# Samples' memory queries copied over the partitions by SyncE's queue instead of by TensorE products

## The chip, the cores and the metric

The kernel runs on one core of one Trainium2 chip. The metric is the time of one execution in microseconds (us). A core has five engines that run their own instruction streams and meet only at semaphores: TensorE (PE, matrix products; PEld is its weight load), VectorE (DVE), ScalarE (ACT), GpSimd (POOL) and SyncE (SP, which here only issues transfers). The on-chip memory has 128 partitions; TensorE's results go into eight banks of PSUM. Transfers issued by SP, ACT and POOL are carried out by 16 DMA engines.

## What is computed

One step of a one-layer hybrid decoder for a prompt of 256 tokens and for 8 samples of one token each. All 264 tokens are projected by the same weights; then come three branches (paged attention, memory cross-attention, RWKV-7), a merge, two layer norms and a mixture of 32 experts. The change touches the memory cross-attention of the 8 samples, each of which has its own cached keys and values:

```
def _mem_attend(q, mem_k, mem_v):
    s = jnp.einsum('bshd,bmhd->bhsm', q, mem_k) * MEM_SCALE
    p = jax.nn.softmax(s, axis=-1)
    return jnp.einsum('bhsm,bmhd->bshd', p, mem_v)

p = x @ w_in        # columns: [sb q|k|v, mem q, rwkv ..., gates]
o_mem = _mem_attend(q_mem.reshape(8, 1, 4, 128), cache_mem_k, cache_mem_v)
```

For the samples q has 8 rows of 512 numbers (4 heads of 128), and cache_mem_k holds 256 rows of 512 numbers for each sample.

## The kernel before

**Stages.** The kernel is written engine by engine, with the order of every stream fixed by hand. (1) The projection `x @ w_in` into `projT`/`pT` (features on partitions, 264 tokens on the free axis), beside the keys of the paged cache: 32 units K0 to K31, each of which DVE multiplies by the sample's query and sums (`page_scores`). (2) A stage of attention from about 187 to 346 us, in which PE multiplies the cached values V0 to V31 by their weights (`sample_values`), with pieces of the gate products and of the output products of the branches (`branches(first, last)`), the prompt's attention, the memory attention and the low-rank products of RWKV between them. (3) The RWKV chain. (4) Merge, layer norm and router. (5) The experts, from about 600 us to the end: 192 pieces of weights of 2048 KB each, eight slots.

**Pages.** A unit is four pages of 256 KB. SP fetches the first two (`first_half`), POOL the other two (`second_half`). Four units fit at a time, so the fetch of V12 waits for PE's use of V8, and so on. PE waits for both halves of a unit (`arrived`).

**The samples' memory scores.** `cached_scores(b)` on DVE multiplies the cached keys of sample b (128 partitions of 2 x 512 numbers) by the sample's query, which must stand on all partitions alike, and sums them by head. The keys come in two transfers of four samples: `("mK", 0)` and `("mK", 1)`, 4 x 512 KB each, in one slot of the ring. SP loads mK 0 after the first half of V11, once the gate weights are used there, and mK 1 after the first half of V25, once DVE has used mK 0. The query is spread over the partitions by PE: `memory_query(b)` calls `q_broadcast`, four products of a column of `pT`, repeated 128 times, with the identity matrix, into bank 0. All eight use bank 0, so `memory_query(b+1)` waits until DVE has done the product of `cached_scores(b)`.

**Order on PE around it.** Queries 0 and 1 stand before and after `branches(36, 40)`, 2 and 3 after V18 and after `low_rank("dec")`, 4 and 5 around `branches(56, 60)`, 6 and 7 among V28 to V31. Between queries 3 and 4 stands `over_heads("kn", ...)`, whose result ACT turns into a root and DVE needs to go on. Between 5 and 6 stands `over_heads("bon", ...)`, which waits for DVE. After query 7 come `sample_sum(7)` (waits for DVE's `keep_own(7)`) and the turning of the samples' scores.

**After it.** DVE signals `rw_clear` when the memory output of the samples has been turned (`mo_sT`); only then does POOL load the RWKV state (`state_in`), for which PE waits after 64 products of `branches(80, 112)`.

**memT and orow.** `memT` (2112 numbers on each partition) holds the turned prompt memory until the `mk` and `mv` products, and from `("o", 0, 0)` on, at about 318 us, the merged rows (`mergedT`). `orow` is a place of 512 numbers whose first 8 partitions take the samples' attention output later.

Of the kernel before, what the change touches and what calls it, by code (L numbers as in the profile page):

```python
# [17 lines left out]
ALU = mybir.AluOpType  # L18
# [81 lines left out]
def psum_plan():  # L100
# [25 lines left out]
        add(("vt", tt), 3 + tt)  # L126
    for tt in range(2):
        add(("mkt", tt), tt)
    for j in range(4):
        add(("shift_out", j), 2 + j)  # L130
    for g4 in range(4):
# [20 lines left out]
    for h in range(MH):  # L152
        add(("mz", h), 1)
        add(("mpT", h), 2)
    for b in range(NB):
        add(("mqb", b), 0)
    add("mzT", 1)
    add("so_sT", 2)
    add("mpTs", 4)
# [86 lines left out]
def build(nc, A, O):  # L246
# [4 lines left out]
    with ctx:  # L251
# [135 lines left out]
        gate_at = lambda dt: pT[:, (V0 if dt < 4 else K0 - 4) + dt, :]  # L387
        gates = pT[:, K0:K0 + KT, :]

        o_mem = [zs[:].rearrange("p b n h -> p (b n h)")[:, T * i:T * i + T] for i in range(3)]  # L390
        MU, DE0, AA0, KKp, KAp, RKp, GNG, GNB = 0, 14, 18, 22, 26, 30, 34, 38

# [60 lines left out]
        def freed_by(name):  # L453
            return free[G.where[name][0]]
# [20 lines left out]
        def load_columns(eng, name):  # L475

            if name[0] == "mkv":
                src, c0, w = mkv, 512 * name[1], 512
            else:
                c0 = 512 * name[1] if name[0] == "win" else GATE0 + 1024 * name[1] + 512 * name[2]  # L480
                src, w = win, min(512, GATE0 - c0) if name[0] == "win" else 512
            eng.dma_start(slot(name).rearrange("p (k n) -> p k n", k=KT)[:, :, 0:w], src[:, :, c0:c0 + w]).then_inc(
                landed[landed_count[name][0]], 16)
# [6 lines left out]
        def _(sp):  # L490
# [14 lines left out]
            def load_cache(name):  # L505

                src = mkc if name[0] == "mK" else mvc
                for b in range(4):
                    sp.dma_start(slot(name).rearrange("p (b m n) -> p b m n", b=4, m=2)[:, b], src[:, 4 * name[1] + b]).then_inc(
                        landed[IN_SLOT[name]], 16)  # L510

            def load_rows(name):

                src = wo[name[1]] if name[0] == "wo" else wout[:, 4 * name[1]:4 * name[1] + 4, :]
                sp.dma_start(slot(name).rearrange("p (k n) -> p k n", k=4), src).then_inc(landed[IN_SLOT[name]], 16)

            load_columns(sp, ("win", 0))
            load_columns(sp, ("win", 1))
            sp.wait_ge(sem("pages_in"), 16)
# [23 lines left out]
            for u in range(32):  # L543
                first_half(("V", u))
                if u == 11:
                    sp.wait_ge(*last_reader(("gate", 0, 0)))
                    load_cache(("mK", 0))
                elif u == 25:
                    sp.wait_ge(*last_reader(("mK", 0)))
                    load_cache(("mK", 1))  # L550
            sp.wait_ge(*last_reader(("gate", 0, 1)))
            load_rows(("wo", 0))
# [245 lines left out]
        def _(pe):  # L798
# [11 lines left out]
            def done(name, ins):  # L810
                ins.then_inc(full[G.where[name][0]], 1)
# [101 lines left out]
            for tt in range(2):  # L913
                b = start(("mkt", tt))
                for h in range(MH):
                    last = tr(b[:, h * P:h * P + P], mkT[:, h, tt * P:tt * P + P])
                done(("mkt", tt), last)
            for ft in range(24, FT):
                gone(pe, ("p", ft))
            pe.wait_ge(sem("shift_cut"), 1)  # L920
# [101 lines left out]
                    last = mm(b[:, 0:256], mvtok[:, mt, h * P:h * P + P], mpT[:, mt, :], mt == 0, mt == 1)  # L1022
                done(("mo", h), last)

            def memory_query(bq):

                q_broadcast(("mqb", bq), MQ0, NP_TOK + bq)

            def low_rank(nm):

                rows = {"dec": slice(0, 64), "aaa": slice(64, 128), "gr": slice(0, 128)}[nm]
# [60 lines left out]
            values(3)  # L1092
            memory_scores(0)
            sample_values(14)
            memory_query(0)
            branches(36, 40)
            sample_values(15)
            sample_sum(2)

            memory_query(1)  # L1100
            memory_turn(0)
            branches(40, 44)
            sample_values(16, 17)
# [1 line left out]
            branches(44, 48)  # L1105
            sample_values(18)
            memory_scores(1)
            memory_query(2)
            sample_values(19)
            low_rank("dec")  # L1110
            memory_query(3)
            sample_sum(3)

            sample_values(20)
# [12 lines left out]
            pe.wait_ge(sem("masks"), 7)  # L1127
            over_heads("kn", T1, "kk_sq")
            memory_turn(2)
            memory_query(4)  # L1130
            branches(56, 60)
            sample_values(24, 25)
            memory_values(2)
            memory_query(5)
            branches(60, 64)
            sample_values(26)
            memory_scores(3)
# [2 lines left out]

            over_heads("bon", T1, "rk_prod", early=6)
            memory_turn(3)
            memory_query(6)
            sample_values(28, 29)
            memory_values(3)
            memory_query(7)
            sample_values(30, 31)
            sample_sum(6)
            sample_sum(7)
# [513 lines left out]
        def _(act):  # L1663
# [47 lines left out]
                move(("vt", tt), vtok[0:rows, tt, :], lambda b: b[0:rows, :])  # L1711
            for tt in range(2):
                move(("mkt", tt), mktok[:, tt, :], lambda b: b[:, :])
            for j in range(4):
                w = min(512, RWT * P - 512 * j)
                move(("shift_out", j), shout[0:9, 512 * j:512 * j + w], lambda b: b[0:9, 0:w])
# [264 lines left out]
        def _(v):  # L1981
# [129 lines left out]
            def cached_scores(b_):  # L2111

                name = ("mK", b_ // 4)
                q = take(v, ("mqb", b_))
                arrived(v, name)
                k = slot(name).rearrange("p (b m f) -> p b m f", b=4, m=2)[:, b_ % 4]
                tt_(k, k, q[:, :].unsqueeze(1).to_broadcast([P, 2, W5]), ALU.mult).then_inc(freed_by(("mqb", b_)), 1)
                gone(v, ("mqb", b_))
                ins = v.tensor_reduce(zm[:, :, MH * b_:MH * b_ + MH], k.rearrange("p m (h d) -> p m h d", h=MH), AX.X, ALU.add)
                if b_ % 4 == 3:  # L2120
                    ins.then_inc(sem("mk_used"), 1)
                else:
                    link(ins)
# [548 lines left out]
```

## Time and profile before

| | |
|---|---|
| median of 3 runs | 1539.38 us (1537.9 to 1541.41) |
| the profiled execution | 1533.79 us, its span 1532.1 us |
| PE busy | 1468.7 us (96%) |
| DVE busy | 570.6 us (37%) |
| ACT busy | 265.8 us (17%) |
| POOL busy | 142.0 us (9%) |
| transfers | 534.30 MB, mean 349 GB/s |

All times in the rows are microseconds from the start of the span of the profiled execution, unless ns is said. Two things are not in the busy times. A matrix product's end is modelled, so PE at 96% is not PE at its peak. And an issue of a transfer by SP, ACT or POOL stands in the timeline with its short issue time; how long the transfer took is in the lines "DMA to landing". A wait is shown as idle time before an instruction, with the one that ended it behind the arrow; "issue" means that the profile shows nothing that it waited for.

### The profile page before, as it was taken

What the parts mean: (1) busy time and instruction counts of PE and PEld (TensorE: products, weight loads), DVE (VectorE), ACT (ScalarE), POOL (GpSimd) and SP (SyncE); (2) the same over time, 40 slices, a digit from 0 to 9 for tenths busy, and PEclk for the clock granted to TensorE, in tenths of its full rate; (3) what the DMA queues carried; (4) which work ended last, traced back from release to release, by engine and by line L of the source; (5) the groups of instructions that cost most, each with busy time, mean ns of one, the idle gap of its engine ahead of it and who ended that gap; (6) DMA issues with size and microseconds to landing.
All of it is one profiled execution on the core that took longest, in us unless ns stands there. A gap on an engine that the chain in (4) does not pass through costs nothing.

```text
span 1532.1 us, 22212 instructions
## 1 busy us (share of the span) xinstructions
PE 1468.7 (96%) x8378; PEld 746.8 (49%) x8378; DVE 570.6 (37%) x993; ACT 265.8 (17%) x534; POOL 142.0 (9%) x267
## 2 busy tenths in 40 slices
PE   7998999899999999999999999999999999999995
PEld 6887545457777754434434434434434434434431
DVE  2999857734445643311311311211211211211214
ACT  1110523232212111111111111111111111111102
POOL 5333232230210101000000000000000000000000
PEclk9999999999999999999999999999999999999998
DMA  9899998893211456999999999999999999999994
GB/s 346 323 366 340 349 351 285 323 305 137 54 57 56 148 245 237 421 428 428 428 430 428 428 429 428 430 428 428 428 428 430 428 429 428 428 430 427 428 427 182
DMA packets 67897, 534.30 MB, mean 349 GB/s; under 512 B 8587, under 2 KB 9686, under 8 KB 35062
## 3 DMA queue, kind: packets, MB, share of 16 engines
q1 hardware_dynamic: 48774, 471.52, 74.7%
q0 software_dynamic: 8656, 41.97, 7.7%
q10 hardware_dynamic: 10400, 19.92, 3.6%
q8 instruction: 42, 0.69, 0.2%
q14 instruction: 25, 0.20, 0.0%
HBM read 528.92 MB, written 4.46 MB: 348 GB/s over the span
## 4 chain that ended last, share of the span: by engine, by line
PE 76%; DVE 9%; issue 7%; DMA 6%; ACT 2%; POOL 0%; POOLq 0%; DVEq 0%; SPq 0%; ACTq 0%
PE bank L813 73%; DVE ring L2005 5%; PE bank L814 3%; DMA early<-in_w_gate_up 2%; DMA arena<-in_w_gate_up 2%; DMA arena<-in_state_rw_wkv 1%; DVE early L2011 1%; DVE arena L2369 0%; ACT memT L1941 0%; DMA arena<-in_x_sample 0%; DVE arena L2345 0%; DVE arena L2073 0%; DVE arena L2458 0%; ACT arena L1669 0%; DVE arena L2354 0%
## 5 line engine op out<-in xcount | busy, mean ns | idle before, releaser
L813 PE MATMUL bank<-arena 64*64 64x64 f32 (+9 forms) x2738 | 290.6, 312 | 6.8 <-ACT arena L1956 1.3
L813 PE MATMUL bank<-projT,ring 128*128 128x264 f32 x1056 | 257.3, 398 | 5.5 <-ACT projT L1669 2.8
L2570 DVE TENSOR_SCALAR arena<-bank 128x256 f32<-128x256 f32 x64 | 26.9, 421 | 629.3 <-PE bank L813 629.3
L813 PEld LDWEIGHTS bank<-arena 64*64 64x64 f32 (+5 forms) x2738 | 183.1, 155 | 128.1 <-issue 114.9
L813 PE MATMUL bank<-ring,projT 128*64 128x512 f32 x1024 | 229.7, 595 | 0.9 <-DMA ring<-in_w_gate_up 0.9
L813 PEld LDWEIGHTS bank<-projT,ring 128*128 128x128 f32 x1056 | 200.1, 194 | 47.4 <-issue 5.0
L813 PE MATMUL bank<-ring,memT 128*64 128x512 f32 (+2 forms) x640 | 168.5, 603 | 5.6 <-ACT memT L1941 4.5
L813 PEld LDWEIGHTS bank<-ring,projT 128*64 128x64 f32 x1024 | 70.6, 137 | 149.9 <-issue 147.3
L813 PE MATMUL bank<-projT 128*64 128x512 f32 (+1 forms) x544 | 118.3, 581 | 0.7 <-DMA projT<-in_w_gate_up 0.7
L1937 ACT ACTIVATE arena<-arena 128x256 f32<-128x256 f32 x64 | 26.7, 416 | 411.5 <-DVE arena L2570 411.5
L813 PEld LDWEIGHTS bank<-ring,memT 128*64 128x64 f32 (+2 forms) x640 | 51.7, 143 | 81.5 <-issue 70.6
L814 PEld LDWEIGHTS bank<-ident,arena 128*128 128x128 f32 (+3 forms) x386 | 48.8, 163 | 71.5 <-issue 63.6
L2005 DVE TENSOR_TENSOR ring<-ring,bank 128x2048 f32<-128x2048 f32 x32 | 72.9, 2278 | 18.3 <-PE bank L813 18.0
L814 PE MATMUL bank<-ident,arena 128*128 128x128 f32 (+3 forms) x386 | 67.1, 288 | 13.0 <-DMA arena<-in_x_sample 6.7
L813 PEld LDWEIGHTS bank<-projT 128*64 128x64 f32 (+1 forms) x544 | 38.3, 140 | 74.0 <-issue 72.3
L1669 ACT ACTIVATE arena<-bank 128x256 f32<-128x256 f32 (+9 forms) x97 | 42.7, 471 | 181.9 <-PE bank L813 115.6
L2011 DVE TENSOR_REDUCE early<-ring 128x32 f32<-128x2048 f32 x32 | 73.1, 2286 | 1.1
L813 PE MATMUL bank<-projT,memT 128*64 128x512 f32 x256 | 59.8, 598 | 3.9 <-ACT memT L1941 3.9
L813 PE MATMUL bank<-arena,projT 128*64 128x512 f32 (+1 forms) x272 | 62.2, 581 | 0.2 <-DMA arena<-in_w_gate_up 0.2
L2585 DVE TENSOR_TENSOR arena<-arena,bank 128x512 f32<-128x512 f32 x64 | 41.0, 681 | 56.7 <-PE bank L813 56.7
L1669 ACT ACTIVATE projT<-bank 128x264 f32<-128x264 f32 (+2 forms) x68 | 26.1, 383 | 207.3 <-PE bank L813 197.2
L813 PE MATMUL bank<-early,projT 128*64 128x512 f32 x256 | 57.7, 592 | 0.2 <-DMA early<-in_w_gate_up 0.2
(288 smaller groups left out, 1075.9 us busy)
## 6 DMA issues: line engine op xcount, KB each, us to landing
ring<-in_w_gate_up SPq DMA_DIRECT2D x64, 2048.0 KB, 20.8
projT<-in_w_gate_up SPq DMA_DIRECT2D x32, 2048.0 KB, 21.7
ring<-in_w_down SPq DMA_DIRECT2D x32, 2048.0 KB, 25.1
arena<-in_w_gate_up SPq DMA_DIRECT2D x16, 2048.0 KB, 21.0
projT<-in_w_down SPq DMA_DIRECT2D x16, 2048.0 KB, 23.8
early<-in_w_gate_up SPq DMA_DIRECT2D x16, 2048.0 KB, 22.6
ring<-in_cache_sb_k SPq DMA_DIRECT2D x64, 256.0 KB, 6.0
ring<-in_cache_sb_k POOLq DMA_DIRECT2D x64, 256.0 KB, 5.8
```

The lines of the kernel that those rows point to most:

```text
L813: mm = lambda out, l, r, first, last, **k: pe.matmul(out, l, r, start=first, stop=last, **k)
L814: tr = lambda out, src, rows=P: pe.transpose(out, src, ident[0:rows, 0:rows])
L1669: act.activation(dst, src_of(b), func, **k).then_inc(freed_by(name), 1)
L1937: act.activation(sg[u % 2], gb[u % 2], ACT.Sigmoid, scale=SWA).then_inc(sem("sg_ready"), 1)
L2005: prod_ = tt_(k, k, q[:, :].unsqueeze(1).to_broadcast([P, 4, W5]), ALU.mult)
L2011: v.tensor_reduce(zs[:, b_, 4 * j:4 * j + 4, :], k.rearrange("p n (h d) -> p n h d", h=SBH), AX.X, ALU.add).then_inc(sem("k_used"), 1)
L2570: ts(g_, chunk[:, 0:512:2], LIMIT, None, ALU.min).then_inc(sem("g_ready"), 1)
L2585: tt_(yacc[:, tt, c], yacc[:, tt, c], bank[b][:, :], ALU.add).then_inc(sem("scatter_added"), 1)
```

## The change

The 32 products of the eight `memory_query` calls and their eight uses of bank 0 are taken out. Instead PE turns the four feature tiles of the samples' memory queries once, early (`mq_rows`, after `mkt`), into 8 rows of 512 numbers in bank 0, and ACT moves them to `orow`. SP then copies row b over all 128 partitions into a quarter of `memT` (512 numbers on each partition), by one transfer for each sample, whose source is the one partition b of `orow`, read 128 times. The copies of samples 0 to 3 are issued after the first half of V11 and ahead of the wait for mK 0's slot, those of samples 4 to 7 after the first half of V25, behind the wait for DVE's use of mK 0 and ahead of mK 1. DVE waits for the copy's semaphore instead of for bank 0, and multiplies by the copy in `memT`.

```diff
@@ psum_plan
+    add("mq_rows", 0)
...
-    for b in range(NB):
-        add(("mqb", b), 0)
@@ build
+        query_rows = memT[:].rearrange("p k t -> p (k t)")
+        query_bc = [query_rows[:, W5 * i:W5 * i + W5] for i in range(4)]
@@ SP
+            def load_queries(b0):
+
+                for i in range(4):
+                    sp.dma_start(query_bc[i], orow[b0 + i:b0 + i + 1, :].unsqueeze(1).to_broadcast([1, P, W5])
+                                 ).then_inc(sem(f"query{i}_in"), 16)
...
             for u in range(32):
                 first_half(("V", u))
                 if u == 11:
+                    gone(sp, "mq_rows")
+                    load_queries(0)
                     sp.wait_ge(*last_reader(("gate", 0, 0)))
                     load_cache(("mK", 0))
                 elif u == 25:
                     sp.wait_ge(*last_reader(("mK", 0)))
+                    load_queries(4)
                     load_cache(("mK", 1))
@@ PE
+            for ft in range(MQ0, MQ0 + 4):
+                gone(pe, ("p", ft))
+            b = start("mq_rows")
+            for t in range(4):
+                last = tr(b[0:NB, t * P:t * P + P], pT[:, MQ0 + t, NP_TOK:T])
+            done("mq_rows", last)
...
-            def memory_query(bq):
-
-                q_broadcast(("mqb", bq), MQ0, NP_TOK + bq)
...
-            memory_query(0)      (and the seven other calls)
@@ ACT
+            move("mq_rows", orow[0:NB, :], lambda b: b[0:NB, :])
@@ DVE, cached_scores
-                q = take(v, ("mqb", b_))
+                v.wait_ge(sem(f"query{b_ % 4}_in"), 16 * (b_ // 4 + 1))
+                q = query_bc[b_ % 4]
...
-                tt_(k, k, q[:, :].unsqueeze(1).to_broadcast([P, 2, W5]), ALU.mult).then_inc(freed_by(("mqb", b_)), 1)
-                gone(v, ("mqb", b_))
+                link(tt_(k, k, q.unsqueeze(1).to_broadcast([P, 2, W5]), ALU.mult))
```

## Rows read from the trace of the kernel before

**Rows 1.** The page: its span, and the last chain's share by engine.

```profile
span 1532.1 us, 22212 instructions
...
PE 76%; DVE 9%; issue 7%; DMA 6%; ACT 2%; POOL 0%; POOLq 0%; DVEq 0%; SPq 0%; ACTq 0%
```

**Rows 2.** Timeline of PE after 187 us: start, duration, instruction, count, [idle before <-releaser].

```profile
187.91 3.73 PE L813 MATMUL bank<-projT,ring 128*128 128x264 f32 x8 [2.24 <-ACT projT L1669]
...
192.57 2.05 PE L813 MATMUL bank<-projT,ring 128*128 128x264 f32 x8
```

**Rows 3.** Timeline of PE: queries 0 and 3, each with what follows it.

```profile
232.30 1.16 PE L813 MATMUL bank<-ident,projT 128*128 128x128 f32 x8
233.29 1.95 PE L813 MATMUL bank<-projT,ring 128*128 128x264 f32 x8
...
253.71 1.16 PE L813 MATMUL bank<-ident,projT 128*128 128x128 f32 x8
254.80 0.60 PE L813 MATMUL bank<-arena,pick 128*8 128x512 f32 x1
```

**Rows 4.** Timeline of PE: the products of V12.

```profile
226.64 1.06 PE L813 MATMUL bank<-ring,early 128*32 128x512 f32 x8 [0.49 <-issue]
```

**Rows 5.** Timeline of SP's issues: V0 to V11, mK 0, mK 1.

```profile
168.77 41.61 SPq L469 DMA_DIRECT2D ring<-in_cache_sb_v  x24
211.65 3.33 SPq L509 DMA_DIRECT2D ring<-in_cache_mem_k  x4
...
264.12 3.43 SPq L509 DMA_DIRECT2D ring<-in_cache_mem_k  x4
```

**Rows 6.** L469, L509: pages of V; V12's last from 217.0; mK 1's last two.

```profile
DMA to landing us min/median/max: 2.8/5.2/9.6
...
DMA to landing us min/median/max: 9.6/9.6/9.6
...
L509 SPq DMA_DIRECT2D ring<-in_cache_mem_k x2: 574/609/644, 266.3 to 267.0; - x2
...
DMA to landing us min/median/max: 7.0/8.2/9.4
```

**Rows 7.** Busy time by stretch: experts' loads, state out, gate biases in.

```profile
core 0: us, PE busy (x) PEld busy (x) DVE busy (x) ACT busy (x) POOL busy (x), PEclk, DMA share, GB/s
651.00:689.00 38.00, 37.53 (x170) 12.02 (x170) 6.96 (x14) 5.04 (x9) 0.00 (x0) 1.00 1.00 427
...
388.00:394.00 6.00, 5.43 (x96) 4.69 (x96) 4.44 (x16) 0.99 (x2) 0.00 (x0) 0.89 0.97 146
...
591.00:592.00 1.00, 0.47 (x3) 0.17 (x3) 0.82 (x3) 0.38 (x1) 0.31 (x1) 1.00 1.00 193
```

**Rows 8.** Timeline of DVE: cached_scores(3)'s end, kn's reader, cached_scores(4), an all-SBUF product.

```profile
262.87 1.22 DVE L2119 TENSOR_REDUCE arena<-ring 128x8 f32<-128x1024 f32 x1
...
276.30 1.80 DVE L2210 RECIPROCAL arena<-arena 128x264 f32<-128x264 f32 x1
278.02 1.16 DVE L2117 TENSOR_TENSOR ring<-ring,bank 128x1024 f32<-128x1024 f32 x1
...
331.56 1.22 DVE L2258 TENSOR_TENSOR arena<-arena 128x1024 f32<-128x1024 f32 x1
```

**Rows 9.** Timeline of PE: the first kn product, and sample_sum(7).

```profile
271.46 1.16 PE L813 MATMUL bank<-arena,blk 128*128 128x264 f32 x4
...
311.55 1.03 PE L813 MATMUL bank<-arena,pick 128*8 128x512 f32 x2 [0.59 <-DVEq L2109]
```

**Rows 10.** Timeline of PE and ACT: the nearest operations to the two added ones.

```profile
175.82 0.71 PE L814 MATMUL bank<-ident,early 128*9 128x128 f32 x5
...
183.26 0.63 ACT L1676 ACTIVATE arena<-arena 128x512 f32<-128x512 f32 x1 [1.08 <-DVE arena L2022]
...
312.62 0.59 ACT L1669 ACTIVATE arena<-bank 8x512 f32<-8x512 f32 x1 [2.62 <-PE bank L813]
```

**Rows 11.** SP's waits from 500 us on; the state's load (L721), issue to landing.

```profile
SPq L582 <- PE bank L813: 893.0, 187, 47.3
...
DMA to landing us min/median/max: 15.5/15.5/15.5
```

More of the change, by code:

```diff
@@ L1094, in _ @@
             sample_values(14)
-            memory_query(0)
             branches(36, 40)
@@ L1098, in _ @@
             sample_sum(2)
-            memory_query(1)
             memory_turn(0)
@@ L1107, in _ @@
             memory_scores(1)
-            memory_query(2)
             sample_values(19)
             low_rank("dec")
-            memory_query(3)
             sample_sum(3)
@@ L1129, in _ @@
             memory_turn(2)
-            memory_query(4)
             branches(56, 60)
@@ L1133, in _ @@
             memory_values(2)
-            memory_query(5)
             branches(60, 64)
@@ L1142, in _ @@
             memory_turn(3)
-            memory_query(6)
             sample_values(28, 29)
             memory_values(3)
-            memory_query(7)
             sample_values(30, 31)
```

## The prediction

> **What bounds the kernel now.** I read the page first: the span is 1532.1 us and the chain that ended last runs through PE for 76% of it [rows 1]. The busy time by stretch then splits the kernel. In the experts' stage, the last 930 us, the DMA engines are at a share of 1.00 and move 427 GB/s (the first of [rows 7]), while each load is issued when PE has freed a slot: SP waits 893.0 us for PE there [rows 11]. So the length of that stage is set by a stream of transfers, and its start by PE: whatever moves PE's arrival at the experts moves the end by as much. The same holds for what lies between: the RWKV state's load takes 15.5 us from its issue [rows 11], is issued behind the samples' memory output, and PE has 64 products beside it, so an earlier or later arrival passes through.
>
> The stage to look at is therefore 187 to 346 us. The PE timeline there has hardly a gap from 187.91 us to the first kn product at 271.46 us [rows 2, 9]; PE bounds it. One short gap matters: V12's products start at 226.64 us after 0.49 us of idle "issue" [rows 4]. V12's last page by SP was issued at 217.0 and landed 9.6 us later, at 226.6 [rows 6]. That is the gap's cause, and it says that SP's queue has no slack at V12: mK 0's four transfers, issued from 211.65 [rows 5], stand in front of it.
>
> From 276.30 us DVE is busy almost without a break until PE's `sample_sum(7)` at 311.55, which waits for DVE [rows 8, 9]. So the second part, from the answer to kn on, is bound by DVE. And `cached_scores(4)` at 278.02 [rows 8] needs mK 1, whose last piece was issued at 267.0 and landed 9.4 us later, at 276.4 [rows 5, 6]: slack of 1.6 us.
>
> **What is removed.** Query 0 holds PE for 233.29 - 232.30 = 0.99 us, query 3 for 1.09 us [rows 3]; queries 1 and 2 lie between (four in all, about 4.1 us). These stand in front of kn, in the part that PE bounds, so 4.1 us come off PE's way to kn, 2.0 of them (queries 0 and 1) ahead of DVE's `memory_max(1)`, from which DVE runs to `cached_scores(3)`. Queries 4 to 7 stand in the part bound by DVE: they bring nothing, PE waits for `keep_own(7)` a little longer [rows 9].
>
> **What is added early.** Four transposes of 8 columns on PE (the nearest, 128 x 9, cost 0.71 us for 5 records [rows 10], so about 1 us) and one move of 8 x 512 on ACT, 0.59 us [rows 10]. Both lie around 176 us. ACT has 1.08 us of idle before it goes on at 183.26, waiting for DVE [rows 10], and PE has 2.24 us before 187.91 [rows 2]. Cover enough: 0. Without that cover it would be 1.6 us.
>
> **DVE.** The product reads a partner in SBUF instead of PSUM: 1.22 us for an all-SBUF product of this size against 1.16 to 1.22 [rows 8]. 0. Its new wait, for the copy, is in front of the wait for mK on the same engine; it costs only what the copies cost.
>
> **The eight copies.** This is what decides. Each issues 256 KB (0.262 MB) of writes on SP's queue. What they pass: mK 0 and the SP halves of V12 to V15 are behind copies 0 to 3; mK 1 and the SP halves of V26 and V27 behind copies 4 to 7. The issues themselves cost SP about 0.85 us each by mK's rows (3.4 us for 4 [rows 5]), part of it inside the 1.3 us between 210.38 and 211.65 in which SP waits for the slot anyway. The trace before has no transfer that reads one partition 128 times, so I bound the price. Lower end: it runs like the experts' loads, at 427 GB/s [rows 7], 0.61 us a copy. Now the other rows: the state's output reads 64 partitions, and with the DMA engines 0.97 busy it moves 146 GB/s; the gate biases go to 32 partitions at a time, and at a share of 1.00 they move 193 [rows 7]. The first of the two has pieces of 256 B at its far end, which may account for part; the second has whole rows of 4096 B. Both say that a transfer with few partitions on its SBUF side is slow even with all 16 engines in it: they wait for each other at one side. A copy here has a single source partition, the narrowest there can be. I take for it one DMA engine's share of the full rate, 427 / 16 = 26.7 GB/s: 0.262 MB / 26.7 = 9.8 us a copy, 39.2 us for four. It is far from the row of 427 and in line with the direction of the two narrow ones. Upper end: if the read goes no better than the state's output did beside the 427 spread over 64 partitions (146 / 8 = 18.3 GB/s for each eighth of them), 14.3 us a copy, 57.2 for four.
>
> The Trainium skill has the mechanism (SBUF — State Buffer, section "Door 1: The DMA port swizzle"): the bandwidth of a DMA goes by how many of 16 SBUF ports its partitions reach, 27.2 GB/s each, and partitions 0 to 3 lie on one port, 4 to 7 on another. By it a copy would be 9.6 us, an estimate from that figure, nearly the value above, and against this change. The trace agrees for 32 partitions (193 GB/s, where eight ports would allow 218); for one partition no row shows it. A second page (DMA: Bandwidth & Descriptors, "How many engines (k)") says that the number of engines follows the slowest dimension that is not 1, so that this copy, 128 rows on both sides, would use all 16.
>
> **The first four copies.** SP's queue has drained of V11's pages at about 213: its last issue was at 210 [rows 5], a median page lands 5.2 us after issue and the quickest 2.8, of which 0.6 is its own data, so 2.2 is fixed latency [rows 6]; 210 + 5.2 - 2.2 = 213.0. Then 39.2 of copies, then mK 0 and V12's half by SP, 2.1 + 0.5 MB at 427 GB/s = 6.1, then 2.2: V12 is there at 260.5 instead of 226.6, 33.9 us later. PE stands still for them; after a stop it runs at half clock for a while: at 187.91 eight products took 3.73 us instead of 2.05 [rows 2], 1.7 us. Together 35.6 us. V13 to V15 follow at 1.2 us each, faster than PE uses them. Less 2.0 for queries 0 and 1, `cached_scores(3)` ends 33.6 us later, at 264.1 + 33.6 = 297.7 [rows 8].
>
> **The last four.** SP issues them then. 1 us for V25's last page, 39.2 of copies, 4.9 for mK 1 (2.1 MB), 2.2 of latency: mK 1 is there at 345.0, where `cached_scores(4)` began at 278.0. The delay is 67.0 us. PE's other 2.1 us (queries 2 and 3) are lost in it. Behind it DVE's chain is as long as before, and all later stages follow unchanged.
>
> Sum on the profiled execution: 1533.8 + 67.0 = 1600.8 us. The median of the runs lies 5.6 us above that execution, so 1539.4 + 67.0 = 1606.4 us. I forecast 1606.
>
> **Rivals.**
> - *The copies are slower or less slow than one engine's share.* With 14.3 us a copy, the two groups give +53.6 - 2.0 and then, by the same steps, +102.9: 1642 us. With two engines' share (53.4 GB/s, 4.9 us a copy) V12 is there at 240.9, +14.3 + 1.7 - 2.0 = +14.0 at `cached_scores(3)`, and mK 1 at 278.1 + 1 + 19.6 + 7.1 = 305.8: +27.8, 1567 us. For: nothing but the distance between the narrow rows. Against: 193 GB/s lies close to half of the full rate, an even step.
> - *The copies are as quick as wide transfers.* Then four of them are 1.05 MB / 427 = 2.5 us in front of V12, which has no slack: +2.4, and +0.4 at `cached_scores(3)`; mK 1 lands 2.5 later on top, at 279.3, against 278.0 needed: +1.3, 1540.7 us (0 to +4). PE's gain is eaten by the wait for a load. For: the two narrow rows have their narrow side elsewhere (output's far side, input's near side), and a repeated read may be served differently. Against: the same rows.
> - *The other side: faster.* Mechanism: the copies cost the queue nothing, since the stretch ahead of V12 isn't full for all 16 engines and reads inside SBUF leave HBM's side alone. Then PE reaches kn 4.1 us earlier, and mK 1, issued 2.0 earlier, lands at 274.4, so `cached_scores(4)` starts at 274.4: -3.6 us, 1535.8 us. It decides from the point where four copies cost less than about 0.5 us of queue time, a rate above that of any row.
> - *The products are gone, but it brings nothing:* for queries 4 to 7 that is already in the sum.
>
> **Chances.** One engine's share 0.62; the dearer copy 0.08; the cheaper one 0.10; quick copies 0.13; the gain 0.07. The range takes the first three, 0.80: from 1560 (cheap copies, with a little less) to 1645 us. What this kernel's measurement can tell from no change is about 0.2%, 3.1 us. Faster by more: 0.06 (most of the last case). Within: 0.01 of that and 0.09 of the quick copies, 0.10. Slower: 0.84.
>
> **What would show it.** In the profile of the changed kernel: a time from issue to landing of about 10, 20, 30 and 40 us for the four copies of each group; a stretch from 213 to 252 us in which the DMA share is high and the GB/s low; PE idle by some 34 us ahead of V12's products; DVE idle by about 35 us (345.0 less 278.0 + 35.6 - 4.1) ahead of L2117 for sample 4; no change in the experts' rate. If the copies land in 3 to 6 us, the quick-copy case holds, and the waits at V12 and `cached_scores(4)` must be looked at. The prediction is wrong most of all if a partition can be read by several DMA engines at once at their full rate.

## The result

The changed kernel takes 1615.78 us (median of 4 runs, 1611.23 to 1620.76), the kernel before on the same chips 1538.64 us, 77.1 us more: 5.0% by the medians; the ratio of the runs is put at 1.0521 (95% interval 1.0491 to 1.0552). The forecast was 1606, +67 on the median.

| | before | after |
|---|---|---|
| profiled execution, its span | 1533.79, 1532.1 us | 1620.29, 1618.5 us |
| PE busy | 1468.7 us (96%) | 1472.6 us (91%) |
| DVE busy | 570.6 us | 571.4 us |

The busy times are level (PE has fewer products, but runs a part of the others at half clock), so the 77 us are waiting. The last chain's share by engine shows where (answering [rows 1]): SPq, SP's issuing, had 0% of the chain and has 5% now.

```profile
PE 76%; DMA 9%; SPq 5%; DVE 4%; issue 3%; ACT 2%; POOL 0%; DVEq 0%; POOLq 0%; ACTq 0%
```

The waits of the changed kernel (engine, tile, line, what it waited for: us in all, times, longest) name the two places. In this kernel.py L823 is PE's product, L2123 the product in `cached_scores`, L470 a page, L510 a piece of mK, L521 a copy.

```profile
PE bank L823 <- DMA ring<-in_cache_sb_v: 73.4, 2, 37.7
...
DVE ring L2123 <- DMA ring<-in_cache_mem_k: 38.2, 1, 38.2
```

PE's timeline has them as V12 (answering [rows 4]) and V26, with kn between (answering [rows 9]), DVE's as `cached_scores(4)` (answering [rows 8]).

```profile
224.67 0.88 PE L823 MATMUL bank<-arena 128*64 128x256 f32 x8 [1.19 <-DVE arena L2085]
...
268.01 1.94 PE L823 MATMUL bank<-ring,early 128*32 128x512 f32 x8 [37.73 <-DMA ring<-in_cache_sb_v]
...
312.89 1.16 PE L823 MATMUL bank<-arena,blk 128*128 128x264 f32 x4
...
358.99 1.93 PE L823 MATMUL bank<-ring,early 128*32 128x512 f32 x8 [35.64 <-DMA ring<-in_cache_sb_v]
```

```profile
357.76 1.23 DVE L2123 TENSOR_TENSOR ring<-ring,memT 128x1024 f32<-128x1024 f32 x1 [38.22 <-DMA ring<-in_cache_mem_k]
```

V12 starts at 268.01 where it started at 226.64, and `cached_scores(4)` at 357.76 instead of 278.02. The timeline of SP's issues (start, duration; answering [rows 5]) and the copies' times to landing, first group, show why:

```profile
214.62 18.73 SPq L521 DMA_DIRECT2D memT<-arena  x4
233.39 21.25 SPq L510 DMA_DIRECT2D ring<-in_cache_mem_k  x4
...
306.65 18.91 SPq L521 DMA_DIRECT2D memT<-arena  x4
325.60 22.13 SPq L510 DMA_DIRECT2D ring<-in_cache_mem_k  x4
```

```profile
DMA to landing us min/median/max: 12.7/12.7/12.7
...
DMA to landing us min/median/max: 31.7/32.5/33.2
```

The copies were issued at 214.62, 215.26, 215.90 and 222.96 and landed at 227.3, 237.4, 247.6 and 256.2 (12.7 us behind the first issue, 33.2 behind the fourth): 10.0, 10.2 and 8.6 us apart. The issues themselves are new: four of mK took 3.33 us [rows 5] and now take 21.25. The first two copies took 0.6 us each to issue, the third 7.0 and the fourth 10.4: as it seems, an issue does not end while too much ahead of it in the queue is undone. V12's pages, behind them, are issued only at 256.30, when the last copy has landed. In the same stretches the DMA engines are busy and move little (busy time by stretch, columns as in [rows 7]: granted clock, DMA share and GB/s are the last three):

```profile
216.00:256.00 40.00, 13.10 (x76) 5.89 (x68) 6.80 (x15) 4.15 (x7) 2.15 (x4) 0.72 0.90 60
308.00:348.00 40.00, 14.12 (x75) 7.62 (x73) 5.73 (x9) 6.80 (x14) 2.70 (x5) 0.72 0.89 50
```

In the experts' stage the page still shows 427 to 430 GB/s in nearly all slices; there nothing changed but the start.

### The profile page after: what moved, and what is told of

Read it like the earlier page. It is cut to its first block, busy times and chain, and to the rows that moved or that the text cites. A ratio compares the mean times of both kernels' runs of the same rounds, so it can differ in the third digit from the quotient of the medians.

```text
span 1618.5 us, 22103 instructions
## 1 busy us (share of the span) xinstructions
PE 1472.6 (91%) x8318; PEld 744.6 (46%) x8318; DVE 571.4 (35%) x993; ACT 266.3 (16%) x535; POOL 141.6 (9%) x267
## 4 chain that ended last, share of the span: by engine, by line
PE 76%; DMA 9%; SPq 5%; DVE 4%; issue 3%; ACT 2%; POOL 0%; DVEq 0%; POOLq 0%; ACTq 0%
PE bank L823 73%; PE bank L824 3%; SPq L510 3%; SPq L521 2%; DMA early<-in_w_gate_up 2%; DMA arena<-in_w_gate_up 2%; DMA ring<-in_cache_sb_v 1%; DMA ring<-in_w_in 1%; DMA arena<-in_state_rw_wkv 1%; DMA ring<-in_w_mem_kv 1%; ACT arena L1673 1%; DVE arena L2374 0%; ACT memT L1946 0%; DMA arena<-in_x_sample 0%; DVE projT L2177 0%
## 5 line engine op out<-in xcount | busy, mean ns | idle before, releaser
L823 PE MATMUL bank<-arena 64*64 64x64 f32 (+9 forms) x2738 | 291.3, 312 | 6.7 <-ACT arena L1961 1.3
L823 PE MATMUL bank<-projT,ring 128*128 128x264 f32 x1056 | 260.4, 402 | 6.4 <-DMA ring<-in_w_in 3.9
L823 PEld LDWEIGHTS bank<-arena 64*64 64x64 f32 (+5 forms) x2738 | 183.6, 155 | 129.4 <-issue 116.3
L823 PE MATMUL bank<-ring,projT 128*64 128x512 f32 x1024 | 229.7, 595 | 1.0 <-DMA ring<-in_w_gate_up 1.0
L823 PEld LDWEIGHTS bank<-projT,ring 128*128 128x128 f32 x1056 | 202.4, 196 | 50.3 <-issue 5.8
L823 PE MATMUL bank<-ring,memT 128*64 128x512 f32 (+2 forms) x640 | 168.5, 603 | 5.9 <-ACT memT L1946 4.5
L823 PEld LDWEIGHTS bank<-ring,projT 128*64 128x64 f32 x1024 | 70.6, 137 | 150.1 <-issue 147.6
L823 PE MATMUL bank<-projT 128*64 128x512 f32 (+1 forms) x544 | 118.2, 581 | 0.4 <-DMA projT<-in_w_gate_up 0.4
L823 PE MATMUL bank<-ring,early 128*32 128x512 f32 x256 | 37.9, 652 | 73.4 <-DMA ring<-in_cache_sb_v 73.4
L1942 ACT ACTIVATE arena<-arena 128x256 f32<-128x256 f32 x64 | 26.7, 417 | 411.5 <-DVE arena L2575 411.5
L823 PEld LDWEIGHTS bank<-ring,memT 128*64 128x64 f32 (+2 forms) x640 | 51.8, 143 | 81.7 <-issue 70.5
L2010 DVE TENSOR_TENSOR ring<-ring,bank 128x2048 f32<-128x2048 f32 x32 | 72.9, 2279 | 18.8 <-PE bank L823 18.5
L1673 ACT ACTIVATE arena<-bank 128x256 f32<-128x256 f32 (+7 forms) x98 | 43.4, 472 | 188.7 <-PE bank L823 119.0
L823 PEld LDWEIGHTS bank<-projT 128*64 128x64 f32 (+1 forms) x544 | 38.2, 140 | 73.7 <-issue 72.3
L823 PE MATMUL bank<-projT,memT 128*64 128x512 f32 x256 | 59.8, 598 | 3.9 <-ACT memT L1946 3.9
L823 PE MATMUL bank<-arena,projT 128*64 128x512 f32 (+1 forms) x272 | 63.2, 585 | 0.2 <-DMA arena<-in_w_gate_up 0.2
## 6 DMA issues: line engine op xcount, KB each, us to landing
arena<-in_w_gate_up SPq DMA_DIRECT2D x16, 2048.0 KB, 20.7
```

The lines of the kernel that those rows point to most:

```text
L823: mm = lambda out, l, r, first, last, **k: pe.matmul(out, l, r, start=first, stop=last, **k)
L1673: act.activation(dst, src_of(b), func, **k).then_inc(freed_by(name), 1)
L1942: act.activation(sg[u % 2], gb[u % 2], ACT.Sigmoid, scale=SWA).then_inc(sem("sg_ready"), 1)
L2010: prod_ = tt_(k, k, q[:, :].unsqueeze(1).to_broadcast([P, 4, W5]), ALU.mult)
```

## The experiments

Theory: each copy costs some 10 us since its source is one partition, during which the DMA engines are held up for everything behind it; each group's delay is passed on to the end. Rivals: a copy runs on one DMA engine, or the price is that of reading one row again and again; it is SP's queue alone that is blocked; only one of the two groups counts.

**One copy by itself.** A small program with the transfers alone, issued by SP or by SP and ACT together.

```
[lambda e: e.dma_start(q(0), one(0))], [lambda e: e.dma_start(q(1), one(1))]    # SP, ACT; one(r): row r, 128 times
...
[lambda e, i=i: e.dma_start(q(i), one(i)) for i in range(4)], []
```

> A kernel of its own that computes nothing of the reference: fourteen stretches of transfers with nothing beside them, each stretch begun when the one before has landed. Theory A (one place of the memory is read, and it gives one DMA engine's share): a copy of one partition to 128, 256 KB, takes 10 to 12 us from issue to landing, from partition 5 as from 0; the same 256 KB from 128 partitions to 128, and from a row in HBM to 128, take 2.5 to 3.5 us each. Two such copies at once, one by SP and one by ACT: if the limit is one partition's, partitions 0 and 1 land after 11 us both; if it is that of a group of neighbouring partitions, 0 and 1 need 20 to 21 us together, and 0 with 64 only 11. The Trainium skill (SBUF — State Buffer, the DMA port swizzle) puts 0 with 1 and with 32 on one port and 4 and 64 on others: by it 20, 20, 11 and 11 us. Four copies in a row on SP: 40 us from partitions 0 to 3. Rival B (the queue or the repeated descriptor is slow, whatever is read): the copy from HBM is as slow as that from one partition, 10 us. Rival C (each copy runs on a single DMA engine): two copies at once need 20 us whatever their partitions, and the DMA engines' share in the stretch is near 0.06 instead of near 1.

From issue to landing: a copy of partition 0 11.1 us, of partition 5 11.1 (one line below stands for both), all 128 partitions to 128 2.3, a row of HBM to 128 partitions 3.0. These are the first three lines; the fourth and fifth are a 2 MB load from HBM beside a copy and alone, the last two copies by SP and ACT at once (the shorter and the longer) from partitions 0 and 1, and from 0 and 64.

```profile
DMA to landing us min/median/max: 11.1/11.1/11.1
...
DMA to landing us min/median/max: 2.3/2.3/2.3
...
DMA to landing us min/median/max: 3.0/3.0/3.0
...
DMA to landing us min/median/max: 16.8/16.8/16.8
...
DMA to landing us min/median/max: 7.7/7.7/7.7
...
DMA to landing us min/median/max: 11.7/16.3/20.8
...
DMA to landing us min/median/max: 11.1/14.9/18.8
```

So the price is in the single source partition. Rival C, one DMA engine for a copy, is out: during the first copy the busy share of the 16 engines was 0.88, at 28 GB/s. The price is not only the copy's own: a 2 MB load that needs 7.7 us alone takes 16.8 beside a copy, and the copy itself 11.5. Of two copies issued together the first lands after 11.1 to 11.7 us as if alone, the second after 20.8 (partitions 0 and 1), 20.7 (0 and 32), 18.5 (0 and 4) and 18.8 (0 and 64). The expectation for the last two was 11 us, and it failed: a copy from another port is hardly quicker. The full-width transfer beside a copy took 11.9 us in place of 2.3. Four copies in a row took 40.0 us from partitions 0 to 3 and 27.5 from 0, 4, 8 and 12.

**The price by number of source partitions.** A second small program, SP alone, each transfer waited for (like the first, one execution).

```
n = P // rows
e.dma_start(q(i), src[first:first + rows, :].unsqueeze(1).to_broadcast([rows, n, W5]))
```

> Computes nothing of the reference: only SBUF to SBUF transfers, each alone, on SyncE's queue. In this order: partition 0 repeated 128 times (2 KB rows); the same to 64 partitions; the same with 1 KB rows; then 256 KB that come from 2, 4, 8, 16, 32, 64 and 128 adjoining partitions; one single row; then two halves from partitions 0 and 1, from 0 and 4, from 0 and 32; four quarters from 0, 4, 8 and 12. Theory (a port of four partitions gives about 26 GB/s to its readers, whatever is read): 11, 6, 6 us; 2 and 4 adjoining partitions no quicker than one (about 11), 8 half of it (about 6), 16 a quarter (about 4), 32 and more at 2.5 to 3 us; halves from 0 and 1 about 11, from 0 and 4 or 32 about 6. Rival (the repeated reading of one row is slow, the partition doesn't matter): 2 partitions about 6, 4 about 4.

The timeline of SP's issues: each starts when the one before has landed, so the difference of two starts is the price. A single row takes 1.76 us, which is nearly all latency. The last line is the store at the end, issued after four quarters from partitions 0, 4, 8 and 12.

```profile
1.28 0.60 SPq L34 DMA_DIRECT2D dst<-src  x1
12.51 0.50 SPq L35 DMA_DIRECT2D dst<-src  x1
18.79 0.48 SPq L36 DMA_DIRECT2D dst<-src  x1
25.05 0.68 SPq L31 DMA_DIRECT2D dst<-src  x1
37.39 0.61 SPq L31 DMA_DIRECT2D dst<-src  x1
49.25 0.62 SPq L31 DMA_DIRECT2D dst<-src  x1
56.12 0.59 SPq L31 DMA_DIRECT2D dst<-src  x1
60.40 0.59 SPq L31 DMA_DIRECT2D dst<-src  x1
63.95 0.57 SPq L31 DMA_DIRECT2D dst<-src  x1
66.95 0.53 SPq L38 DMA_DIRECT2D dst<-src  x1
69.27 0.60 SPq L39 DMA_DIRECT2D src<-dst  x1
71.03 0.52 SPq L25 DMA_DIRECT2D dst<-src  x1
82.15 0.46 SPq L25 DMA_DIRECT2D dst<-src  x1
91.10 0.46 SPq L25 DMA_DIRECT2D dst<-src  x1
102.16 0.54 SPq L25 DMA_DIRECT2D dst<-src  x1
108.41 0.37 SPq L56 DMA_DIRECT2D out_y_sample<-dst  x1
```

| 256 KB from | us | | us |
|---|---|---|---|
| 1 partition | 11.23 | half the rows (64) | 6.28 |
| 2 adjoining | 12.34 | half the row length (1 KB) | 6.26 |
| 4 adjoining | 11.86 | one single 2 KB row | 1.76 |
| 8 | 6.87 | halves from 0 and 1 | 11.12 |
| 16 | 4.28 | halves from 0 and 4 | 8.95 |
| 32 | 3.55 | halves from 0 and 32 | 11.06 |
| 64 | 3.00 | quarters from 0, 4, 8, 12 | 6.25 |
| 128 | 2.32 | | |

The time goes by bytes (half of either kind takes 6.3 us), not by reads of one row: 2 and 4 adjoining partitions, whose rows are read 64 and 32 times, are no quicker than one; 8 are. 11.23 less the 1.76 of a single row is 9.47 us, 27.7 GB/s. The busy time by stretch, for 2 adjoining, 4 adjoining and the halves from 0 and 32 (granted clock, DMA share, GB/s last), tells the port from the engine:

```profile
26.00:36.00 10.00, 0.00 (x0) 1.00 0.12 24
38.00:48.00 10.00, 0.00 (x0) 1.00 0.22 24
...
92.00:101.00 9.00, 0.00 (x0) 1.00 0.89 28
```

With two sixteenths of the engines busy and with 0.89 of them the rate is nearly the same, 24 and 28 GB/s. So the number of DMA engines is not what is short; where more of them take part, more of them are busy for the same bytes. Two expectations failed: halves from 0 and 32 took 11.06 us, not 6, as if from one port (as the pairs of copies above already had it), and those from 0 and 4 took 8.95, also more than 6. The quarters from four ports took 6.25 us, 16 adjoining partitions in one transfer 4.28: several transfers from different ports do not run beside each other in full. Why is not shown.

**No copies at all.** Neither copies nor products: the operand of DVE's product is a block that lies in SBUF anyway.

```
-                    gone(sp, "mq_rows")
-                    load_queries(0)
...
-                    load_queries(4)
...
-                v.wait_ge(sem(f"query{b_ % 4}_in"), 16 * (b_ // 4 + 1))
-                q = query_bc[b_ % 4]
+                q = ktok[:, 0, :]
```

> The changed kernel without any copy and without the waits for them: the rows are turned and moved, DVE multiplies the cached keys by other numbers (the prompt's keys) that are there anyway. It leaves out the spreading of the queries. It prices the removal of the products alone. The prediction's steps: 4.1 us less on PE up to kn, nothing after it, bounded by mK 1's landing: 3.6 us off, 1535 us. Rival: the 3.6 us are given back in the part that DVE bounds, 1538 us.

1538.63 us beside 1536.05, ratio 1.0013 (0.9989 to 1.0036). All eight products are gone and nothing is gained; the rival of the expectation holds. PE's timeline, then the stretch from 252 to 264 us:

```profile
227.67 1.94 PE L820 MATMUL bank<-ring,early 128*32 128x512 f32 x8 [2.22 <-issue]
...
240.24 0.66 PE L821 MATMUL bank<-ident,arena 128*128 128x128 f32 x4 [1.48 <-DVE arena L2137]
...
253.67 3.38 PE L820 MATMUL bank<-projT,early 64*128 64x264 f32 x8 [1.33 <-ACT projT L1790]
```

```profile
252.00:264.00 12.00, 10.47 (x31) 4.52 (x30) 11.58 (x25) 5.29 (x10) 2.02 (x4) 0.72 0.57 216
```

V12 waits 2.22 us for its pages where it waited 0.49 [rows 4]; then PE waits 1.48 for DVE's softmax, where it did not wait, and 1.33 for ACT, where it waited 0.44; and the granted clock of that stretch is 0.72 (1.2 GHz instead of 2.4 for part of it), where the kernel before has 1.00. The eight products at 253.67 take 3.38 us; in the kernel before, at 251.37, they took 2.41. The 4.1 us of PE time had stood in front of waits. The clock is no accident of this execution: in the traces of all eight kernels in this section that leave out the products of queries 0 to 3 the granted clock falls soon after the same wait of 1.33 us (to 0.72 or, in two of them, 0.50 in the lowest 6 us). In the kernel before and in the one with the last four copies alone, which keep them, it stays at 1.00 there. The changed kernel is the exception, with the wait and without the fall.

**A wide source, and a source in HBM.** The copies as they are, but from 128 partitions to 128; and in the second kernel the eight rows are stored to HBM once, after V0, and each copy reads its row there.

```
-                    sp.dma_start(query_bc[i], orow[b0 + i:b0 + i + 1, :].unsqueeze(1).to_broadcast([1, P, W5])
+                    sp.dma_start(query_bc[i], ktok[:, 0, :]
...
+                    sp.dma_start(query_bc[i], scratch[b0 + i].partition_broadcast(P)
```

> The changed kernel with the eight copies reading 128 partitions (the prompt's keys, so the samples' memory scores are computed from other numbers than their queries) instead of one. Same queue, same places, same bytes, same order. Theory A: each copy costs about 0.6 us of queue time, as in the quick-copy case of the prediction: PE's wait at V12 is 2 to 4 us, cached_scores(4) is 0 to 4 us later than before, the kernel takes 1537 to 1543 us. Rival B (the copies cost because of what they stand in front of, or because they run from SBUF to SBUF): still over 1590 us.

> The changed kernel with the 8 rows first written to HBM (16 KB, by SP after V0) and the eight copies read from there, in the same places of SP's queue. The output is the reference's. Theory A: an HBM row isn't the narrow place, so a copy costs 0.6 to 0.8 us of queue time, and the time is that of the kernel with 128 source partitions within 2 us: 1537 to 1544 us. Rival B: a row that is read 128 times is slow wherever it lies: over 1590 us.

1546.42 us, ratio 1.0079 (1.0049 to 1.0109), and 1546.97, ratio 1.0087 (1.0056 to 1.0117): both above what I expected, 1543 and 1544 at most. Even quick copies cost. V12 and `cached_scores(4)` with the wide source (with HBM's, the waits are 5.93 and 3.30 us):

```profile
230.28 1.06 PE L823 MATMUL bank<-ring,early 128*32 128x512 f32 x8 [4.45 <-issue]
...
286.48 1.23 DVE L2123 TENSOR_TENSOR ring<-ring,memT 128x1024 f32<-128x1024 f32 x1 [2.84 <-DMA ring<-in_cache_mem_k]
```

Of the 77 us of the change, some 67 are thus due to the narrow source (77.1 less about 10), and 10 to the rest: eight transfers of 256 KB in front of loads without slack, and the products' removal, which by itself brought nothing (1538.63). Beside the kernel without copies the quick ones cost about 8 us.

**The first four alone, the last four alone.** The other four queries are computed by the products again, at their old places.

```
+                if bq not in (0, 1, 2, 3):
+                    q_broadcast(("mqb", bq), MQ0, NP_TOK + bq)
```

> Samples 0 to 3 take their query from the copies, samples 4 to 7 from the products as in the kernel before. Theory (each group of copies holds the DMA queues for about 40 us and hands its own delay on to the end): V12's products wait for about 37 us of copies, as in the changed kernel; cached_scores(4) then has no second group ahead of it. About +38 to +43 us: 1574 to 1579 us on a chip where the kernel before takes 1536. Rival (one of the two groups is hidden, and the other carries nearly all of the 77 us): either about 1540 or about 1610 us.

> Samples 0 to 3 by the products, samples 4 to 7 by copies issued in front of mK 1. Theory: mK 1 is issued about 19 us later by the copies that are blocked in front of it and lands about 40 us later than before; with 1.6 us of slack cached_scores(4) starts about 37 us later. 1570 to 1577 us, and this gain over 1536 added to that of the first four gives the 80 us of the changed kernel within 5 us. Rival (one group hidden): 1540 or 1610.

On a chip where the kernel before takes 1530.67: 1579.4 (ratio 1.032, 1.0278 to 1.0361) and 1574.54 (1.0285, 1.0228 to 1.0342). Each group costs 40 to 50 us, none is hidden. PE's timeline with the first four alone (V12); DVE's with the last four (`cached_scores(4)`), where PE then waits 35.19 us at V26:

```profile
268.31 1.94 PE L825 MATMUL bank<-ring,early 128*32 128x512 f32 x8 [38.10 <-DMA ring<-in_cache_sb_v]
```

```profile
319.65 1.22 DVE L2140 TENSOR_TENSOR ring<-ring,memT 128x1024 f32<-128x1024 f32 x1 [37.74 <-DMA ring<-in_cache_mem_k]
```

Both came out dearer than expected. By medians they add to +92.6 us (48.7 + 43.9), 15 more than both together, not the 5 I allowed; added up, the intervals of the two ratios (5.1 to 7.0%) overlap that of the changed kernel (4.9 to 5.5%). The profiled executions happen to add up, across chips: 1580.0 and 1573.98 against 1533.79 are +46.2 and +40.2, and the changed kernel's is +86.5. I take the difference for scatter between executions and chips; it isn't settled.

**Spread out, and on another queue.** The first four alone again, the copies once before V4, V6, V8 and V10, once on ACT's queue right behind the move of the rows.

```
+                if u in (4, 6, 8, 10):
+                    load_query(sp, u // 2 - 2)
                 first_half(("V", u))
...
+            gone(act, "mq_rows")
+            for i in range(4):
+                act.dma_start(query_bc[i], orow[i:i + 1, :].unsqueeze(1).to_broadcast([1, P, W5])
```

> As with the first four alone, but the four copies are not issued as a burst: one each in front of the V pages 4, 6, 8 and 10 on SP's queue, some 5 us apart, from about 190 us on. Theory A (a copy holds all 16 DMA engines for its 10 us, whatever stands around it): the pages behind are late by the same 40 us in all, less the few us by which pages there are ahead of PE; 1568 to 1577 us. Theory B (the time is lost because four blocked issues in a row keep SP from issuing pages and mK 0): with pages between the copies the queue keeps working, and at most 10 to 20 us remain; 1546 to 1556 us.

> As with the first four alone, but ScalarE's queue issues the four copies, right after it has moved the rows, at about 180 us; SP's queue holds only pages and mK 0, as before. Theory A (the copies hold the DMA engines themselves): pages by SP and GpSimd's queue come late all the same, PE waits 30 to 40 us in all for V pages between 190 and 235 us; 1565 to 1580 us. Theory B (order on SP's queue and its blocked issues): SP issues as before, the copies run beside it at one engine's cost; 1537 to 1545 us, and V12 at about 228 us.

1569.52 us (ratio 1.0256, 1.0212 to 1.03) and 1567.91 (1.0262, 1.0211 to 1.0313), +38.9 and +37.2: theory A in both. Spreading the copies gains about 10 of 49 us by the medians, no more (the intervals overlap). PE's timeline, spread copies:

```profile
214.94 1.93 PE L825 MATMUL bank<-ring,early 128*32 128x512 f32 x8 [9.44 <-DMA ring<-in_cache_sb_v]
...
256.59 1.94 PE L825 MATMUL bank<-ring,early 128*32 128x512 f32 x8 [5.74 <-issue]
```

Between these two it waited another 7.04 us, at 241.80. With the copies on ACT's queue the pages of SP and POOL, issued from 175 to 200 us, took 23.8 and 21.5 us to land (a median page: 5.2 [rows 6]), though no copy stood on their own queues:

```profile
ring<-in_cache_sb_v POOLq DMA_DIRECT2D x6, 256.0 KB, 21.5
ring<-in_cache_sb_v SPq DMA_DIRECT2D x4, 256.0 KB, 23.8
memT<-arena ACTq DMA_DIRECT2D x4, 256.0 KB, 29.8
```

The time is as theory A has it, the place is not: PE waited only 5.6 us for pages (3.21, 1.96 and 0.40). The blocked issue now stood on ACT, and PE's largest wait was for ACT's next move:

```profile
197.39 2.60 PE L817 MATMUL bank<-projT 64*128 64x256 f32 x8 [17.83 <-ACT arena L1680]
```

**Other source partitions.** The changed kernel, its eight rows moved. One more ACT operation repeats each query's column 4 or 16 times before the transposes, so that query i lies on partitions 4i to 4i + 3, or 16i to 16i + 15; the copies read partition 4i, or all of the 16 eight times each.

```
+            act.activation(orow[:, 0:4 * NB * 16].rearrange("p (t q r) -> p t q r", t=4, q=NB),
+                           pT[:, MQ0:MQ0 + 4, NP_TOK:T].unsqueeze(3).to_broadcast([P, 4, NB, 16]), ACT.Copy
...
+                    sp.dma_start(query_bc[i], orow[16 * (b0 + i):16 * (b0 + i) + 16, :].unsqueeze(1).to_broadcast([16, 8, W5])
```

> The changed kernel with its eight rows on partitions 0, 4, 8, ... 28 instead of 0 to 7 (one more ScalarE operation and the transposes with 32 columns put them there). Theory (port): four copies from four ports took 27.5 us where four from one port took 40; each group is shorter by some 12 us, and the time 20 to 30 us under the changed kernel: 1585 to 1597 us. Rival (a copy is slow on its own engines, the port of its source doesn't matter): 1610 to 1620 us.

> The changed kernel with every query on 16 partitions (query i on 16 i to 16 i + 15, transposes with 128 columns), each copy reading 16 partitions 8 times each. Theory (port): a copy reads four ports, 2.5 us plus latency, four of them 10 to 12 us with the pages behind; +8 to +14 us a group less what is gained: 1550 to 1566 us where the kernel before takes 1536. Rival (a repeated row costs what it costs): as the changed kernel, 1610 to 1620. Floor: the wide source, 1546.

Rows apart: 1586.44 us (ratio 1.0327, 1.0266 to 1.0388). Sixteen partitions a copy: 1551.92 (1.0113, 1.0053 to 1.0173), beside 1534.02 of the kernel before. Times to landing of the first group's copies, and V12, for the one and the other:

```profile
DMA to landing us min/median/max: 11.5/18.9/21.6
```

```profile
247.79 1.94 PE L823 MATMUL bank<-ring,early 128*32 128x512 f32 x8 [23.06 <-DMA ring<-in_cache_sb_v]
```

```profile
DMA to landing us min/median/max: 6.9/7.4/7.5
```

```profile
231.72 1.94 PE L823 MATMUL bank<-ring,early 128*32 128x512 f32 x8 [6.62 <-issue]
```

Both times lie in the range that the theory gave and far from the rival's 1610 to 1620. The same bytes, the same number of copies, in the same places on the same queue: what differs is the partitions they are read from (and one ACT operation more), and the cost goes from +77 over +52 to +18 us. That settles the mechanism inside the kernel too. No version beats the kernel before. The kernel without copies says that no other way to spread the queries can win much while the rest stays as it is: its operand is free, and it is level with before within 0.4%.

## Why the prediction was right, and where it was off

**The bound and the two places: right.** V12 without slack and mK 1 with 1.6 us were where the time went, and it passed through to the end: the state's load, 330.62 in the kernel before, is issued at 412.49, 81.9 us later, behind 79.7 at `cached_scores(4)`.

**The price of a copy: right number, wrong reason.** 9.8 us were taken; copies landed 8.6 to 10.2 apart, and the small program gives 9.5 plus latency. But the working, "one DMA engine's share of the full rate", names the wrong resource: the transfer from two adjoining partitions kept 0.12 of the engines busy and took 12.3 us, one with 0.89 took 11.1. That one engine's share of the full rate (26.7 GB/s) and what one partition gives (27.7) lie so close is luck for the forecast; by its own reasoning the rows pointed only to a narrow side. The rule that stood beside it in a sentence of its own had the right resource. The Trainium skill (SBUF — State Buffer, section "Door 1: The DMA port swizzle") gives four partitions and the four that lie 32 higher one port of 27.2 GB/s; this case agrees on the transfers that ran alone and on which partitions go together (27.7 GB/s; 4 adjoining as slow as 1; halves from 0 and 32 as slow as from 0 and 1; 0 and 4 quicker). My expectation for 0 and 32 had left the second half of that rule out, and my 11 us for two copies from different ports took for granted that two ports work at once, which it does not say: 18.5 and 18.8 us came. The Trainium skill's rule on the engines (DMA: Bandwidth & Descriptors, section "How many engines (k)") agrees as well: a slowest dimension of 2 kept 0.12 of the engines busy, one of 128 kept 0.88 (the first copy of the small program).

**The first group: V12 at 260.5 was said, 263.9 came.** V12 is 41.4 us later (268.01), but PE was 4.1 later already at 224.67 (before: 220.53), ahead of any effect of the copies. PE had lost them by 162 us, in longer waits for pieces of `w_in` and `w_mem_kv`, before the first changed instruction, and the two kernels with the rows moved show 219.12 and 219.49 at that place; so I take them for scatter of one execution. The missing 3.4 us are the failed step "The issues themselves cost SP about 0.85 us each". The issues behind the slow copies stand until some of these are done, so V12's page goes out at 256.30, after the last copy has landed at 256.2, instead of right behind mK 0 in a queue that is already filled: V12 starts 11.8 us behind the last copy's landing, where the forecast had 6.1. The copies themselves were done 2.3 us ahead of the forecast, which hid a part of it. (The slow clock behind the stop cost 1.4 us, not 1.7: V12's products and the next group took 3.30 for 1.94.)

**The gain of 4.1 us: not there.** The step "These stand in front of kn, in the part that PE bounds" failed. The kernel without copies shows it: what PE saves it loses again in waits for pages, DVE and ACT, and in part at half clock. In the changed kernel kn is 41.4 us later (312.89 against 271.46 [rows 9]), as V12 is: by the forecast it should have been 2.4 less (1.7 for the clock, 4.1 gained). PE's waits for DVE and ACT on the way, 1.55 and 1.33 us for 0 and 0.44, are these 2.4 us. From V12's products to kn's it takes 44.8 us in the kernel before and 44.9 in the changed one, and 46.7 to 48.3 in the eight others without these products: never less. This is the larger lesson, as it also decides what any other way of doing this could bring.

**The second group: mK 1 at 345.0 was said, it landed at 357.7.** With the scatter of 4.1 taken out it is 8.6 us late. The copies were issued at 306.65, 42.5 us behind mK 1's old issue at 264.12 [rows 5]; without the scatter 38.4, where 33.6 was said: 4.8, in the main the two errors above (3.4, and 2.0 not gained). From there to mK 1's landing it took 51.0 us instead of 47.3 (1 + 39.2 + 4.9 + 2.2): 3.7, again blocked issues, 22.13 us for mK 1's four.

Together: +67.0 + 8.6 = +75.6 at `cached_scores(4)`, of +77.1 by the medians. The profiled execution, at +86.5, has 4.1 of scatter in it and 6.8 us behind `cached_scores(4)`; of these 2.1 lie ahead of the state's load (PE's granted clock was half from 373.3 to 383.6 us and from 390.4 to 400.6, behind stops) and 1.8 in that load, 17.3 us for 15.5 [rows 11]. The other 2.9 are not traced.

**Rivals.** Quick copies were priced at 1540.7, +1.3 on the median; the wide source, which is that case, costs +10 (1546.42 beside 1536.05). The slip is in the main the same as above, no gain on PE: with the wide source V12 was 3.6 us later (230.28; 2.4 was said), but kn 5.5 (276.99) and `cached_scores(4)` 8.5. "Faster" fell with the kernel without copies. As forecast, the early transposes and the move (nothing in the two kernels with four times the columns or sixteen either), DVE's operand (1.23 us against 1.16 to 1.22) and the experts' rate cost nothing.

## What to carry to other kernels

Price a transfer inside SBUF by the partitions it reads as well as by bytes: one partition gives about 27 GB/s, and while it is read 128 times the transfers behind it and beside it come later by about that time (a narrow side that is written was not tested here). If a row must go to all partitions by DMA, let it come from HBM (3.0 us for 256 KB) or from many partitions on different ports (4.3 us from 16), and ask first what is queued behind it; in this kernel even these two were 11 and 18 us slower than the products. Before work is moved off the bounding engine, take it away altogether in an experiment: here that showed level time, so no replacement in its place had anything to win.

## What the runs showed of the hardware

- A copy out of one SBUF partition, or from four adjoining ones, goes at 24 to 28 GB/s with two sixteenths of the DMA engines in it or nearly all. Two copies from different ports (0 and 64) that are issued together still take 18.8 us, not 11.1. That engines which wait at one port don't serve the other transfer meanwhile would explain it; no run shows the engines one by one.
- This reaches other queues: a 2 MB load on ACT's queue went from 7.7 to 16.8 us beside one copy on SP's.
- An issue can block: behind two undone copies SP's third issue took 7.0 us and the fourth 10.4, and the four together 18.7 us where four of mK took 3.33. Four copies from 128 partitions took 3.24 us to issue in the same place. On ACT that stops computing: PE waited 17.83 us for it.
- Without the products of queries 0 to 3 the granted clock fell in eight of nine kernels, in a stretch where the kernel before has 1.00 (to 0.72 from 252 to 264 us in the one without copies), and took part of the gain back. What it is about the ninth, the changed kernel, is open.
